# Counting the lead of the weight splits in weight pieces alone in a hybrid attention layer

## The edit

`REACH[p]` is the last position whose piece is taken at position p. Before, it was p + 3 until `TAIL`. Now it is the position of the third weight piece behind those already passed at p; gate pieces aren't counted. Around a unit piece at position 92, with gate pieces at 93 and 94 and own pieces from 95 on, this gives:

| at position | taken before | taken after |
|---|---|---|
| 90 (own) | 93 (gate) | 93, 94 (gates), 95 |
| 91 (own, last of its group) | 94 (gate) | 96 |
| 92 (unit) | 95 | 97 |
| 93 (gate) | 96 | none |
| 94 (gate) | 97 | none |
| 95 (own) | 98 | 98 |

Before position 90 and behind position 352, where the last gate piece lies, nothing differs. The order of the stream, the rings and the tasks are the same.

```diff
 TAIL = POSITION["V", FOX_HEADS - 1, 2] + 1
-REACH = [p + AHEAD if p < TAIL else min(p + AHEAD + (p - TAIL + 1), p + FAR_AHEAD, len(ITEMS) - 1)
+W_AT = [POSITION[item] for item in W_ITEMS]
+W_DONE = [sum(q <= p for q in W_AT) for p in range(len(ITEMS))]
+REACH = [W_AT[W_DONE[p] + AHEAD - 1] if p < TAIL else min(p + AHEAD + (p - TAIL + 1), p + FAR_AHEAD, len(ITEMS) - 1)
          for p in range(len(ITEMS))]
 SPLIT_AT = [range(REACH[p - 1] + 1 if p else AHEAD, REACH[p] + 1) for p in range(len(ITEMS))]
```

## What the kernel has to compute

```python
ada = c @ w_ada[l] + b_ada[l]
shift, scale, gate = jnp.split(ada, 3, axis=-1)
h = _layer_norm(x) * (1.0 + scale[:, None, :]) + shift[:, None, :]
proj = h @ w_in[l]
...
y_fox = (o_fox * jax.nn.silu(g_fox)) @ w_br_fox[l]
y_swa = (o_swa * jax.nn.silu(g_swa)) @ w_br_swa[l]
merged = jax.nn.sigmoid(m_fox) * y_fox + jax.nn.sigmoid(m_swa) * y_swa
sub = merged @ w_out[l]
z = DEEPNORM_ALPHA * x + gate[:, None, :] * sub
x = _layer_norm(z) * ln_g[l] + ln_b[l]
```

## Where the time went without the edit

| | |
|---|---|
| median of 3 runs | 875.95 us (874.96 to 916.1) |
| profiled execution, its own time | 877.84 us |
| span of the slowest core in its records | 875.9 us |
| spans of all cores | 866.6 to 875.9 us |
| TensorE, matmuls | 821.1 us busy (94%) |
| VectorE | 557.4 us busy (64%) |
| ScalarE | 403.8 us busy (46%) |
| chain that ended last, share of TensorE | 76% |
| gate pieces | 64, of 0.75 us on VectorE, from 322.8 us on |

### One profiled run, no edit

The page is one execution under the profiler, slowest core; times in us unless marked ns, Lnnn a source line. Parts: engine busy times, 40 slices in busy tenths (PEclk is TensorE's granted clock), DMA queues, the critical chain, the costliest instruction groups (busy, mean ns, idle before and its releaser), DMA issues.

```text
span 875.9 us, 14227 instructions; the slowest of 8 cores (866.6 to 875.9 us)
## 1 busy us (share of the span) xinstructions
PE 821.1 (94%) x4204; PEld 633.1 (72%) x4204; DVE 557.4 (64%) x863; ACT 403.8 (46%) x692; POOL 9.6 (1%) x30
## 2 busy tenths in 40 slices
PE   5789999999999999998999999999999999999983
PEld 1366666677789987887787777778887787777762
DVE  4556565477463375775666666666666555669976
ACT  4522222335563364544454544444545444567852
POOL 1000000000000000000000000000000000000000
PEclk9889999999999999999999999999999999999997
DMA  8999986445666477776878777867787556999991
GB/s 257 322 327 326 333 281 224 122 113 170 163 167 174 130 200 222 219 214 168 228 195 236 209 217 192 246 199 225 210 233 212 173 165 211 320 323 306 331 315 52
DMA packets 80434, 195.59 MB, mean 223 GB/s; under 512 B 9308, under 2 KB 11996, under 8 KB 78056
## 3 DMA queue, kind: packets, MB, share of 16 engines
q1 hardware_dynamic: 71600, 181.44, 70.3%
q10 hardware_dynamic: 8760, 13.25, 4.9%
HBM read 188.88 MB, written 5.77 MB: 222 GB/s over the span
## 4 chain that ended last, share of the span: by engine, by line
PE 76%; DMA 9%; DVE 6%; ACT 3%; issue 3%; ACTq 1%; SPq 1%; DVEq 0%
PE units L1323 36%; PE own_bank L1312 8%; PE own_bank L1314 7%; PE own_bank L1313 7%; DMA w_raw<-w_main 4%; PE turn_bank L1337 3%; DMA x_raw<-x_turned 3%; DMA late_f<-w_main 3%; DVE w_lo L949 2%; PE own_bank L1323 2%; ACT w_hi L636 1%; PE score_banks L1307 1%; PE score_banks L1323 1%; PE turn_bank L1307 1%; PE turn_bank L1535 1%
## 5 line engine op out<-in xcount | busy, mean ns | idle before, releaser
L949 DVE TENSOR_TENSOR w_lo<-w_raw,w_hi 128x512 fp32r<-128x512 f32 x341 | 228.3, 690 | 170.7 <-ACT w_hi L636 168.1
L636 ACT CAST w_hi<-w_raw 128x512 fp32r<-128x512 f32 x341 | 205.2, 622 | 200.0 <-PE units L1323 110.5
L1323 PE MATMUL units<-h_hi,w_hi 128*128 128x512 f32 x480 | 155.6, 405 | 1.6 <-DVE w_lo L949 0.9
L1323 PE MATMUL units<-h_lo,w_hi 128*128 128x512 f32 x480 | 151.6, 397 | 0.0
L1323 PE MATMUL units<-h_hi,w_lo 128*128 128x512 f32 x480 | 151.3, 396 | 0.0
L1312 PE MATMUL own_bank<-w_hi,h_hi 128*128 128x512 f32 (+1 forms) x288 | 114.8, 399 | 10.1 <-DVE w_lo L949 9.5
L1313 PE MATMUL own_bank<-w_lo,h_hi 128*128 128x512 f32 (+1 forms) x288 | 110.9, 385 | 0.0
L1314 PE MATMUL own_bank<-w_hi,h_lo 128*128 128x512 f32 (+1 forms) x288 | 110.8, 385 | 0.0
L1323 PEld LDWEIGHTS units<-h_hi,w_lo 128*128 128x128 f32 x480 | 90.6, 189 | 22.1
L1323 PEld LDWEIGHTS units<-h_lo,w_hi 128*128 128x128 f32 x480 | 90.4, 188 | 22.1
L1323 PEld LDWEIGHTS units<-h_hi,w_hi 128*128 128x128 f32 x480 | 86.6, 189 | 20.5 <-issue 3.2
(11 more groups left out here) (287 smaller groups left out, 1060.5 us busy)
## 6 DMA issues: line engine op xcount, KB each, us to landing
w_raw<-w_main SPq DMA_DIRECT2D x392, 256.0 KB, 4.4
late_f<-w_main SPq DMA_DIRECT2D x47, 512.0 KB, 18.4
ada_ring<-w_ada_tiles SPq DMA_DIRECT2D x11, 2048.0 KB, 19.0
ada_more<-w_ada_tiles SPq DMA_DIRECT2D x5, 2048.0 KB, 21.0
w_raw<-w_main SPq DMA_DIRECT2D x15, 512.0 KB, 19.7
x_raw<-x_turned SPq DMA_DIRECT2D x7, 1024.0 KB, 19.0
staged<-staging ACTq DMA_DIRECT2D x18, 256.0 KB, 3.5
w_raw<-w_start SPq DMA_DIRECT2D x8, 384.0 KB, 22.0
```

What stands on the lines that cost most here:

```text
L636: nc.scalar.copy(slot_hi[w_slot(w)], raw).then_inc(S["piece_hi"], 1)
L949: tt(slot_lo[w_slot(w)], raw, slot_hi[w_slot(w)].bitcast(F32), ALU.subtract).then_inc(S["piece_lo"], 1)
L1323: last = mm(banks[a], w, h[:, k, halves[a]], start=(k == 0 and part == 0), stop=(stop and part == 2))
```

## A guess before measuring

TensorE was taken as the bound from 322 to 673 us, busy 343.65 of 351 us. Perhaps 0.5 us won in each of four groups, 1 to 2 us in all, gave 874.5 us, between 868 and 881.

## On the chip

The kernel needs nearly the same time, 0.49% more.

| | before | after |
|---|---|---|
| median of 11 runs | 875.71 us | 881.24 us |
| range | 873.01 to 916.1 us | 877.6 to 953.93 us |
| ratio | | 1.0049, 95% interval 1.0031 to 1.0068 |
| profiled execution, its own time | 877.84 us | 877.6 us |
| span of the slowest core | 875.9 us | 875.5 us |

What follows compares the result with a forecast made beforehand.

Steps and rivals of the forecast that it cites:

- where the time is: Gate-piece stage, 322 to 673 us: TensorE's stall at the window score chain, 2.08 us, once for each of four groups.
- ceiling: Four window score groups: about four times 2 us plus the slow matmuls behind, some 10 us in all; little of it expected.
- the stall moves: Window score groups: TensorE's stall goes from second to fourth own piece, which comes at 398.6 us against 398.9 before.
- the delay of the chain: Vector engine, window score groups: two more splits of 0.69 us ahead push the score chain back by about 1.4 us.
- the rival named: Gate-piece stage: earlier transfer waits before tasks cost some 0.3 us at each of 32 unit pieces, near 884 us; no separate chance.
- the central sum: Four window score groups: early splits win only in vector-engine idle time, perhaps 0.5 us a group, 1 to 2 us in all.

## Afterwards

### Why the prediction was wrong

The prediction was 874.5 us, 868 to 881, a gain of 1 to 2 us. The kernel takes 881.24 us in the median, and by the ratio it is 0.49% slower, some 4.3 us. Below, the stretch is TensorE's work from matmul 1650 to 3380, which holds the gate pieces, and all its times are means over the eight cores.

**Main cause.** Four times in the stage, once for each group of window heads, the vector and the scalar engine must run the score chain (scores, maximum, exponentials) during one unit piece of TensorE. The new lead puts the splits of two more own pieces ahead of that chain, and these wait there for their weight transfers to land. The chain thus starts 2.48 us behind the unit piece's start instead of 0.39 us, and TensorE stalls for 7.1 instead of 4.9 us over the four groups. With the new lead around these four chains alone the kernel took 1.0037 times the time of before; with the new lead everywhere but there, 0.9996 times; with the chain put ahead of the two splits and the new lead kept, 0.9929 times.

**Right: where the time is, with too high a ceiling.** The prediction took the stall behind the window score chain as the one the change acts on. It read that stall in one group, as 2.08 us, and multiplied by four, which with the slow matmuls behind it made about 10 us as the ceiling. Only the first group has such a stall: the other three have about 1 us each, 4.9 us in all four. With the chain ahead of the two splits, the time fell by 5.8 us (873.4 to 867.61), and the stalls of the stretch were 0.4 us, against 5.7 in the trace of before.

**Right: the stall moves.** It said that the stall goes from the second own piece to the fourth rather than away. Before, it is at the second own piece in all four groups (1.95, 1.04, 0.98, 0.97 us); after, it is at the third and fourth (2.6, 1.7, 1.2, 1.6 us) and none is left at the second. One time behind this was not what the trace shows: the fourth piece of before was put at 398.9 us, with 0.7 us for each of two pieces, but at the lower granted clock these took 1.28 us each and it came at 400.02.

**Wrong: the delay of the chain, the step that failed.** The prediction let two splits of 0.69 us push the chain back by 1.4 us, which would just balance the 1.4 us that two more ready own pieces give TensorE (two of about 0.70 us). The term that it left out is the wait of these splits for their transfers. The chain was pushed back by 2.09 us (2.48 - 0.39), in the first group by 2.66. With transfers of half the size it was pushed back by 0.71 us (0.99 - 0.28): by 1.22 in the first group and by 0.54 in each of the others, where the vector engine had idled 0.58 us just ahead of the chain with the old lead. So the splits' own time is less than the 1.4 us it was set at, and what was left out of the sum was larger: the remaining 1.4 us go with the size of the transfers. In the timeline of after, the vector engine idles 1.81 us for a high part that itself waited 1.88 us for its transfer, right ahead of the chain.

**The balance, checked.** New stall = old stall + delay of the chain - 1.41 us, the time of two own pieces. For groups 2 to 4 this gives 1.04 + 2.09 - 1.41 = 1.72, 0.98 + 1.60 - 1.41 = 1.17 and 0.97 + 2.01 - 1.41 = 1.57 us; the traces have 1.70, 1.20 and 1.55. In the first group it gives 3.20 against 2.62: there the chain itself took less time when it started late (4.08 us from its start to the exponentials with the old lead and 3.43 us with the new one, with full and with halved transfers). With halved transfers the same balance has the other sign: 0.97 + 0.54 - 1.41 = 0.10 us for each of the groups 2 to 4, measured 0.10, and the stretch with the new lead was 3.5 us shorter than with the old one. The break-even is a delay of 1.4 us; the change stood at 2.1.

**Half right: the rival named.** The strongest way to slower was that waits for transfers come in front of the tasks. That is the mechanism. But it was priced as 0.3 us at each of 32 unit pieces, and the waits cost nothing at 28 of them: with the old lead at the score groups only, the scalar engine waited 70 to 87 us for transfers, against 25 to 49 before, and the time was that of before. It was also given too small a place: the central sum knew the 49.0 us of such waits from the profile, and yet counted the two splits at their busy time.

**Left out: the spread of the cores.** The metric is the slowest core, and the prediction reckoned with one. Before, five of eight cores run the stretch in 373.8 to 375.1 us and the slowest in 378.6. After, they spread from 374.4 to 382.7. The chain's start now hangs on when a transfer lands, and that differs from core to core: in the first group it lies between 1.6 and 4.5 us behind the unit piece's start after, while with halved transfers and the old lead it is at 0.28 us, and the stretch at 373.8 us, on all eight. The core with the longest stretch isn't the slowest of the whole kernel in either trace, since the first 450 matmuls alone take 72.1 to 77.8 us on different cores, so the 4.1 us between the two longest stretches are not the measured loss. Over all runs that the ratio counts, the new lead at the four chains alone raised the mean span of the eight cores by 2.1 us (867.9 to 870.1) and that of the slowest by 3.3 us (871.3 to 874.6).

**The other microsecond.** Of the 2.8 us a core, 1.8 are stalls. The other 1.0 sits in matmuls that follow each other at larger distance, and it goes with the granted clock. Within the stretch the clock fell to 1.2 GHz on two of the eight cores before (once each) and on six after (nine times in all). The matmuls outside the stalls lose 3.4 to 3.7 us on every core whose clock stayed up, of either kernel, 4.6 to 5.2 us on a core with one short fall, 6.2 us on the one where it stayed down longest (core 3 before), and 6.1 to 6.3 us where it fell twice. What stays open is why the clock fell on one core and not on another.

"Perfetto Trace Analysis" in the Trainium skill, section "Per-engine timelines", says of the scalar and the vector engine that they are strict FIFO: an instruction doesn't overtake the one ahead of it. The timeline of after agrees: the scalar engine's tanh of a finished product comes at 391.05 us, behind the cast that waited for its transfer until 390.53, although TensorE had gone on to the unit piece at 388.08.

### What to carry to other kernels

On an engine that works in program order, look-ahead work is not free because the engine has idle time: price it at its busy time plus the wait for its data, and ask which latency-bound chain stands behind it. More lead pays only by what it gives the consumer (here 1.4 us for two pieces) less what it delays such a chain (here 2.1 us). Put the short critical chain first and the look-ahead behind it, into the time in which the engines wait for each other: the same lead then gained 0.7% where it had lost 0.5%.

### What the runs showed of the hardware

Behind some stalls of TensorE the granted clock fell, in a stage where the engine is otherwise full. The clock is the third column from the end. Before, core 0, ahead of the stall of 2.08 us and just behind it:

```profile
392.00:394.50 2.50, 2.50 (x12) 2.02 (x11) 1.53 (x4) 0.66 (x3) 0.00 (x0) 1.00 0.29 89
397.50:400.80 3.30, 3.30 (x8) 2.63 (x9) 2.66 (x5) 1.20 (x3) 0.00 (x0) 0.52 0.62 197
```

and after, core 7, behind its stalls of 1.32 and 2.00 us:

```profile
392.00:393.60 1.60, 1.60 (x8) 1.28 (x8) 1.60 (x5) 0.62 (x1) 0.00 (x0) 1.00 0.97 341
401.20:402.40 1.20, 1.20 (x7) 1.20 (x6) 1.09 (x3) 0.00 (x0) 0.00 (x0) 0.50 0.90 258
```

1.00 is 2.4 GHz and 0.50 is 1.2 GHz. On core 0 a matmul of 512 columns starts every 0.43 us behind the stall instead of every 0.235, and the nine matmuls up to 401.18 us take 1.6 us more for it, nearly as much again as the stall. On core 7 of after the first matmuls behind the second stall still started every 0.23 us; the clock was down only from about 400.8 us on.

The length of the stall alone did not decide it. Core 4 of after stalled as long and kept the full clock:

```profile
397.55 0.48 PE L1314 MATMUL own_bank<-w_hi,h_hi 128*128 128x512 f32 x1 [1.99 <-DVE w_lo L951]
397.60:402.00 4.40, 4.40 (x24) 3.67 (x25) 3.75 (x7) 2.02 (x5) 0.00 (x0) 1.00 0.65 152
```

A stall of 1.52 us on core 7 before, at the second own piece of the first group, left the matmuls at 0.39 us length too, those of the full clock. The stretch from 200 to 322 us has a granted clock of 1.00 on all cores of both traces.

"TensorE: Matmul & The Clock Gate" in the Trainium skill, section "HAM oscillation", describes a kernel in which the wait for data, some 3 to 5 us, between short bursts of matmuls sends each next burst to half clock. Here single waits of about 2 us in a stream that is otherwise full were followed by half clock on some cores and by the full clock on others.
